# mLSTM heads: bias product, sample score, numerator and state products widened to all 128 rows and columns with zeros

## The diff under test

The operands of four kinds of matmul are made full size and padded with zeros: the ones row and the bias row (1 row to 128), the sample score with its values (64x64 to 128x128), the shifted query block of the numerator (64 columns to 128) and the sample keys of the state product (64 rows to 128). GpSimd writes the zeros, and semaphores (`bmo_g`, `one_g`, `kz_g`) order them before the writes of the data.

```diff
-        bmo = sbt("bmo", [1, 1024], BF16)
+        bmo = sbt("bmo", [128, 1024], BF16)
...
             e.memset(ones32, 1.0).then_inc(s["consts"])
+            e.memset(bmo, 0.0).then_inc(s["bmo_g"])
...
-                    e.dma_start(out=bmo, in_=prm[6:7, :]).then_inc(s["ld_bc"], 16)
+                    e.wait_ge(s["bmo_g"], 1)
+                    e.dma_start(out=bmo[0:1, :], in_=prm[6:7, :]).then_inc(s["ld_bc"], 16)
...
-        sxcs2 = pair((2, 64)); qTs2 = pair((2, 64)); kps2 = pair((256,), 64); vxs2 = pair((258,), 64); tos2 = pair((258,), 64)
+        sxcs2 = pair((2, 64)); qTs2 = pair((2, 64)); kps2 = pair((256,), 64); vxs2 = pair((258,)); tos2 = pair((258,), 64)
...
-        Z2 = pair((2, 124))
+        Z2 = pair((2, 188))
...
-        STms = AR.alloc(64, (64,), BF16); kx2 = pair((256,), 64)
+        STms = AR.alloc(128, (128,), BF16); kx2 = pair((256,))
...
-        mutok = msk[0:64, 0:256]; ntok = msk[0:16, 256:512]; oner = msk[0:1, 512:576].bitcast(BF16)
+        mutok = msk[0:64, 0:256]; ntok = msk[0:16, 256:512]; oner = msk[:, 512:576].bitcast(BF16)
...
-            e.memset(oner, 1.0)
+            e.memset(oner, 0.0).then_inc(s["one_g"])
+            e.memset(oner[0:1, :], 1.0)._wait_ge(s["one_g"], 1)
             for i in range(2):
-                e.memset(vxs2[i][:, 256:258], 1.0)
+                e.memset(vxs2[i], 0.0).then_inc(s["one_g"])
+                e.memset(vxs2[i][0:64, 256:258], 1.0)._wait_ge(s["one_g"], i + 2)
...
         def pool_m(e):
             e.wait_ge(s["pz_g"], 1)
             e.wait_ge(s["rm_v"], 1)
+            e.wait_ge(s["Us_p"], 32)
+            e.wait_ge(s["Sb_a"], 32)
+            e.memset(STms, 0.0)
+            e.memset(kx2[0], 0.0)
+            e.memset(kx2[1], 0.0).then_inc(s["kz_g"])
...
-                     rhs=bmo[0:1, hm * 256:(hm + 1) * 256].unsqueeze(1).to_broadcast([1, two, 256]), start=True, stop=False)
+                     rhs=bmo[:, hm * 256:(hm + 1) * 256].unsqueeze(1).to_broadcast([128, two, 256]), start=True, stop=False)
...
             if b == 0:
+                e.wait_ge(s["kz_g"], 1)
...
-                e.matmul(bN[0:64, 0:257], lhsT=STms, rhs=vxs2[hm % 2][:, 0:257], start=True, stop=False)
+                e.matmul(bN[:, 0:257], lhsT=STms, rhs=vxs2[hm % 2][:, 0:257], start=True, stop=False)
...
-                e.matmul(bN[0:64, 0:257], lhsT=Z2[r % 2][:, kc, 60 - 4 * b:124 - 4 * b], rhs=Cgq2[r % 2][:, kc, :], start=False, stop=(b == 15 and kc == 1))
+                e.matmul(bN[:, 0:257], lhsT=Z2[r % 2][:, kc, 60 - 4 * b:188 - 4 * b], rhs=Cgq2[r % 2][:, kc, :], start=False, stop=(b == 15 and kc == 1))
...
-            e.tensor_scalar(out=kx2[r % 2], in0=kps2[hm % 2], scalar1=rowm32[:, b:b + 1], scalar2=None, op0=ALU.mult).then_inc(s["kx_v"])
+            e.tensor_scalar(out=kx2[r % 2][0:64, :], in0=kps2[hm % 2], scalar1=rowm32[:, b:b + 1], scalar2=None, op0=ALU.mult).then_inc(s["kx_v"])
...
                     if bs_:
+                        e.wait_ge(s["kz_g"], 1)
...
-                        e.scalar_tensor_tensor(out=STms, in0=bank[0:64, 0:64], scalar=ectok[0:64, 16, bh:bh + 1], in1=smask, op0=ALU.mult, op1=ALU.mult).then_inc(s["St_v"])
+                        e.scalar_tensor_tensor(out=STms[0:64, 0:64], in0=bank[0:64, 0:64], scalar=ectok[0:64, 16, bh:bh + 1], in1=smask, op0=ALU.mult, op1=ALU.mult).then_inc(s["St_v"])
...
-                e.tensor_copy(out=vxs2[hm % 2][:, 0:256], in_=bank[0:64, 0:256]).then_inc(s["v_v"])
+                e.tensor_copy(out=vxs2[hm % 2][0:64, 0:256], in_=bank[0:64, 0:256]).then_inc(s["v_v"])
```

More of the change, by code:

```diff
@@ L128, in build_nc @@
         sems("ld_x0 ld_x1 ld_x2 ld_x3 ld_x4 ld_x5 ld_x6 ld_x7")
-        sems("consts setup_v setup_p lb silu ada_p mod_v xsq_a xr_g xn xT_p hT_v")
+        sems("consts setup_v setup_p lb silu ada_p mod_v xsq_a xr_g xn xT_p hT_v bmo_g")
         def x_rows(i):
@@ L1195, in build_nc @@
         sems("ld_wm ld_wmo ld_buf ld_n ld_C0 ld_C1 ld_C2 st_C0 st_C1 st_C2 st_oC st_ons st_oc")
-        sems("bufT_p bufT_v pz_g rm_v")
+        sems("bufT_p bufT_v pz_g rm_v one_g kz_g")
         sems("mu_p mz_p cv_p q_p k_p mo_p K_p V_p mA_p mO_p mU_p ns_p sr_p mT_p muT_p")
```

## The computation

```python
proj = jnp.dot(h, w_in) + b_in                       # mo is one part of it
...
def step(carry, inp):                                # per chunk; the samples are chunks of 4 tokens
    s = jnp.einsum('bthd,bjhd->btjh', qc, kc) * Dm
    num = inter[..., None] * jnp.einsum('bthk,bhkv->bthv', qc, C) + jnp.einsum('btjh,bjhv->bthv', s, vc)
    den = inter * jnp.einsum('bthk,bhk->bth', qc, nv) + jnp.sum(s, axis=2)
    h = num / jnp.maximum(jnp.abs(den), jnp.exp(-m_t))[..., None]
    C_new = dec[..., None, None] * C + jnp.einsum('bjh,bjhk,bjhv->bhkv', wC, kc, vc)
...
h_m = jax.nn.sigmoid(mo.astype(F32)).reshape(B, T, MLSTM_HEADS, MLSTM_DH) * h_m
```

## Where the time went without the edit

| | before |
|---|---|
| time, median of 3 runs | 984.39 us (982.74 to 1051.55) |
| span of the profiled execution, slowest core | 979.5 us |
| spans of the 8 cores | 966.2 to 979.5 us |
| mean granted TensorE clock, slowest core | 0.968 |
| TensorE busy | 845.5 us (86%), 6698 matmuls |
| VectorE, ScalarE, GpSimd busy | 607.9, 519.2, 252.8 us |
| chain that ended last | TensorE 58%, VectorE 12%, issue 12%, ScalarE 7%, GpSimd 5%, DMA 4% |

### One profiled run, no edit

One profiled execution on the slowest core, in us unless ns is written; L12 is line 12 of the kernel. 1 busy time (PEld: TensorE's weight loads), 2 busy tenths in 40 slices (PEclk: granted clock), 3 DMA queues, 4 the chain that ended last, 5 costly groups with the idle time before them and its releaser, 6 DMA issues.

```text
span 979.5 us, 21204 instructions; the slowest of 8 cores (966.2 to 979.5 us)
## 1 busy us (share of the span) xinstructions
PE 845.5 (86%) x6698; PEld 479.7 (49%) x6698; DVE 607.9 (62%) x1294; ACT 519.2 (53%) x1008; POOL 252.8 (26%) x388
## 2 busy tenths in 40 slices
PE   1378998999999897988996899888997999799996
PEld 1244755555565655654553455544554455344442
DVE  3276677766667767744675666664775566666654
ACT  2276849496876968445554355544553455222221
POOL 2161020404132241324333223320333333301000
PEclk9999999989999999998999999999999999899999
DMA  9997132526454365423345132622352666849643
GB/s 168 222 227 146 25 82 79 113 75 132 91 135 91 97 127 131 119 79 113 89 108 141 48 98 87 152 78 67 97 120 87 122 132 150 194 135 127 211 146 112
DMA packets 80088, 116.40 MB, mean 119 GB/s; under 512 B 6458, under 2 KB 64350, under 8 KB 77936
## 3 DMA queue, kind: packets, MB, share of 16 engines
q1 hardware_dynamic: 69600, 88.29, 31.2%
q0 software_dynamic: 9232, 26.24, 17.2%
q10 hardware_dynamic: 1152, 0.52, 0.2%
HBM read 105.46 MB, written 35.81 MB: 144 GB/s over the span
## 4 chain that ended last, share of the span: by engine, by line
PE 58%; DVE 12%; issue 12%; ACT 7%; POOL 5%; DMA 4%; DVEq 0%; another core or an unknown queue 0%; SPq 0%; ACTq 0%; POOLq 0%
DMA arena<-xp 4%; PE bD L2225 3%; PE bA L2225 3%; PE bA L544 3%; PE bB L2225 3%; PE bC L544 3%; PE bC L2225 3%; PE bD L1501 3%; PE bB L1501 2%; PE bB L544 2%; PE bA L1501 2%; DVE mixT L919 2%; PE bD L544 2%; PE bC L1501 2%; DVE arena L995 2%
## 5 line engine op out<-in xcount | busy, mean ns | idle before, releaser
L1943 DVE SCALAR_TENSOR_TENSOR arena<-arena,gbc,bUT 128x512 f32<-128x512 f32 x64 | 47.5, 742 | 58.9 <-PE bUT L1615 58.8
L1931 DVE SCALAR_TENSOR_TENSOR arena<-arena,gbc,bUT 128x514 f32<-128x514 f32 x60 | 44.8, 747 | 62.6 <-PE bUT L1594 62.5
L1795 ACT ACTIVATE arena<-arena 128x256 bf16<-128x256 f32 x64 | 26.7, 418 | 75.4 <-DVE arena L1936 75.4
L490 POOL TENSOR_TENSOR arena<-arena 64x1024 bf16<-64x1024 bf16 x8 | 15.1, 1884 | 189.5 <-DVE arena L1023 189.5
L1487 POOL TENSOR_TENSOR arena<-arena 128x4 f32<-128x4 f32 (+1 forms) x20 | 18.8, 940 | 137.5 <-DVE arena L1997 134.8
L1457 POOL TENSOR_TENSOR mixT<-arena 128x512 bf16<-128x512 f32 (+1 forms) x40 | 38.6, 986 | 59.7 <-DVE arena L2146 59.6
L995 DVE SCALAR_TENSOR_TENSOR arena<-arena,bUT 128x128 f32<-128x128 f32 x120 | 41.6, 347 | 18.1 <-PE bUT L594 7.6
L808 ACT ACTIVATE arena<-arena 128x128 bf16<-128x128 f32 x128 | 44.7, 396 | 11.2 <-DVE arena L995 8.4
L544 PE MATMUL bC<-hT,wbuf 128*128 128x512 bf16 (+1 forms) x216 | 47.6, 359 | 3.3 <-DVE hT L218 1.6
L544 PE MATMUL bA<-hT,wbuf 128*128 128x512 bf16 (+1 forms) x200 | 44.5, 360 | 6.6 <-DVE hT L218 2.5
L1432 POOL CAST arena<-arena 128x512 bf16<-128x512 f32 x64 | 39.6, 619 | 41.1 <-DMA arena<-sC 41.0
(11 more groups left out here) (490 smaller groups left out, 2172.6 us busy)
## 6 DMA issues: line engine op xcount, KB each, us to landing
arena<-sC SPq DMA_DIRECT2D x64, 256.0 KB, 2.9
oCs<-arena SPq DMA_DIRECT2D x64, 256.0 KB, 3.2
mixT<-rsd SPq DMA_DIRECT2D x8, 1056.0 KB, 7.3
wbuf<-xp SPq DMA_DIRECT2D x16, 512.0 KB, 4.3
wbuf<-w_h POOLq DMA_DIRECT2D x12, 512.0 KB, 7.1
ohs<-arena SPq DMA_DIRECT2D x6, 1024.0 KB, 5.2
arena<-xp SPq DMA_DIRECT2D x10, 512.0 KB, 12.2
hT<-w_out POOLq DMA_DIRECT2D x8, 512.0 KB, 10.1
```

The source lines that it names most:

```text
L1931: e.scalar_tensor_tensor(out=Cst, in0=Cst, scalar=gbc[:, 4 * (j - 1) + i, hm:hm + 1], in1=U, op0=ALU.mult, op1=ALU.add)._wait_ge(s["mU_p"] ...
L1943: e.scalar_tensor_tensor(out=Cin[r % 3], in0=Cin[r % 3], scalar=gbc[:, 16 + b, hm:hm + 1], in1=bUT.rearrange("p (a b) -> p a b", a=2)[:, : ...
```

## Measured

New time over old: 0.989, so faster.

The changed kernel takes 974.17 us (median of 4 runs, 970.72 to 977.32) against 984.38 us: the ratio is 0.989, 95% interval 0.9846 to 0.9934. It is faster by 1.1%, some 10 us, within the 2% band. The profiled execution took 973.89 us, its slowest core 972.3 us. Some executions fall into a slower state of the chip (one of the four of the kernel before, two of ten in each of the two experiments with small half-row products), and the medians and ratios here are those of the others.

A forecast was written before the change was run, and what follows sets the result against it. The prediction took TensorE, fed in program order, to bound the kernel where the change acts. It summed -3 us from the clock and +1 from the rest to 982 us, range 972 to 988.

The forecast's parts named there:

- TensorE, fed in program order, bounds the stretch: Where the change acts: TensorE is busy most of the mLSTM stretch, idling mainly for GpSimd's cast (11.9 us) and VectorE's update (8.6 us).
- Padding removes nothing from the array's time, 0 to 1 us: Padded products on TensorE: as many columns stream as before, so using all rows and columns is worth about 0 to 1 us.
- A wider weight load, 1 to 2 us: State product's weight load: exposed at most where TensorE waits for the cast, costing 1 to 2 us over 64 rounds.
- One to three stretches of low clock fewer, 2 to 5 us: TensorE's granted clock: one to three drops fewer, each giving back about 1.7 us, a gain of 2 to 5 us.
- fuller products: TensorE's thin stretches: whether the clock drops behind one may turn on how much of the array its products fill.
- Memsets and the new wait, 0 to 2 us: GpSimd's memsets at the start and before the mLSTM stage, and VectorE's wait before the first score: 0 to 2 us added.
- the strongest way to slower is a late hand-over: Hand-over from the HGRN2 stage: late memsets delay it and the array goes cold, costing 5 to 8 us, 991 us.
- The sum, 982 us with 972 to 988: Whole kernel: -3 us from the clock, +1 from the rest, giving 982 us, range 972 to 988.
- within 2%: Whole kernel: time changes by no more than 2% either way, chance 0.93.
- many clock drops avoided: mLSTM stretch, case faster than forecast: nearly all clock drops vanish and the kernel ends near 968 us.

## Afterwards

### Why the prediction was right in its range and wrong in its main term

The main cause of the 10 us is that TensorE no longer changes the shape of the array in use (its rows and columns) at the padded products. Between the first sample score and the last state product, here called the mLSTM stage, there were 276 such changes before and 47 after. A change holds back the next weight load, and where one went the step from start to start fell by 93 to 101 ns: from 209 to 114 ns from numerator to state product, from 317 to 216 from the bias product to the next. A small product of 16 columns added to the changed kernel shows it by itself: put on 64 rows instead of 128, with all else alike, it lengthened the steps around it by 94 and 86 ns, and the kernel took 976.87 us instead of 971.47. The mean span of the 8 cores, averaged over the runs, was 968.1 us instead of 962.6.

- *TensorE, fed in program order, bounds the stretch.* Right in the main. From the first numerator product of a round to the first gate product behind its bias product TensorE took 0.95 us before and 0.66 after, and the stage shrank by 12.3 us on the mean of the 8 cores (the mean core). But some 22 us of issue were gone, so issue on TensorE did not bound the whole of it.
- *Padding removes nothing from the array's time, 0 to 1 us.* This is the step that failed: it puts the changes of shape at nothing, and they were worth some 22 us of issue, and about 9 us of time by the stage with the clock's part taken out. The records of the padded products hardly changed, from 285 and 278 ns to 275 and 274. But the records overlap: one of 257 columns lasts 275 ns, while full products of this size start 109 ns apart. A gap of 93 ns between two starts disappears inside the overlap, and no row of TensorE's idle time showed it. The group rows of the weight loads did, before any change was made. In the kernel before, core 7, 445 to 860 us (busy us, mean ns, idle before them):

```profile
L1537 PEld LDWEIGHTS bA<-wbuf,hT 128*128 128x128 bf16 x128 | 11.9, 98 | 3.1 <-issue 1.8
L1612 PEld LDWEIGHTS bS<-arena 128*64 128x64 bf16 x124 | 8.7, 108 | 29.4 <-issue 27.5
L1615 PEld LDWEIGHTS bUT<-arena 64*128 64x128 bf16 x124 | 7.1, 94 | 21.1 <-issue 21.1
```

  The mark is 27.5 and 21.1 us of idle time put down to "issue" before the loads of the numerator (L1612) and state products (L1615), against 1.8 us before 128 loads of the gate's group. Not all of it is the price of a change: in the changed kernel 21.2 and 9.5 us are left. The Trainium skill, page "TensorEngine Tiling (Array Packing)", section "Tiling Modes", says: "Changing tiling mode (not just tile) drains the TensorE". The trace agrees in that the next load is held back to some 200 ns behind the last product's start; from it alone one cannot tell a drain from a load that is merely not let ahead.
- *A wider weight load, 1 to 2 us.* Wrong in sign. The product meant is the numerator, which the prediction calls the state product. Its load of 64 columns took 108 ns and that of 128 takes 97 ns.
- *One to three stretches of low clock fewer, 2 to 5 us.* Near. On the mean core the time at 0.5 of the full clock (1.2 of 2.4 GHz) inside the stage fell from 27.7 to 21.8 us, at most 3 us of gain. The reason offered, fuller products, is not borne out: with all large products full and only the small one on 64 rows the half clock was back at 26.9 us, while with two such products it was 22.6. What moves it is not settled; it scatters between the cores of one execution by more than these differences.
- *Memsets and the new wait, 0 to 2 us; the strongest way to slower is a late hand-over.* Right in size, and the hand-over did not cost the 5 to 8 us feared. The stage starts 1.5 us later on the mean core, and 0.9 to 1.9 us later in every variant with the padding's memsets; the new memset at the start takes 0.95 us, and the three ahead of the first round some 0.7 us, behind which the cast waits 3.47 us for its DMA anyway. GpSimd's timeline after:

```profile
435.55 0.20 POOL L1443 MEMSET arena<- 128x128 bf16 x1
435.69 0.32 POOL L1444 MEMSET arena<- 128x256 bf16 x1
435.94 0.31 POOL L1445 MEMSET arena<- 128x256 bf16 x1
436.20 0.19 POOL L1434 COPY arena<-arena 128x2 bf16<-128x2 bf16 x1
436.37 0.30 POOL L1435 TENSOR_SCALAR arena<-arena,gbc 128x8 bf16<-128x8 bf16 x1
440.15 0.61 POOL L1436 CAST arena<-arena 128x512 bf16<-128x512 f32 x1 [3.47 <-DMA arena<-sC]
```

- *The sum, 982 us with 972 to 988.* The time, 974.17 us, fell into the lower part of the range, and "within 2%" came true; but the gain was 10 us and not 2.4, because the term of the changes of shape was missing. That the range held the time was luck: its lower part stood for many clock drops avoided, and the clock gave 3 us at most.

Why only 9 of some 22 us arrive, the clock aside, is shown in part: TensorE then stands in waits that it had covered before. The steps from other products into a round summed to 28.4 us before and 29.1 after on the mean core, although 6 us of changes had gone from them; the longest waits there are for GpSimd's cast of the state. The waits of TensorE after, core 7, 445 to 850 us (who waited for whom, us in total, times, longest):

```profile
PE bS L1622 <- POOL arena L1436: 12.7, 14, 1.7
PE bO L1591 <- DVE arena L2045: 6.4, 10, 2.9
PE bUT L1625 <- DVE arena L1941: 4.5, 13, 0.7
```

Before, the first of these was 11.9 us in 9 waits. The other steps at the changed products shrank: numerator to state product by 6.5 us, out of a round by 5.3, out of and into the bias product by 3.4 and 1.8, together 17.0 us. The stage shrank by 12.3, and where the other 4 us went was not traced.

### What to carry to other kernels

Where small products stand among full ones, count the changes of rows and columns in use, not the size of the products: here each change costs some 95 ns of issue, of which less than half reached the end, and zeros that make a 64-row, 64-column or one-row product full cost nothing in its own time; the memsets and waits that they need started the stage 1.5 us later. With the rounds alone padded the kernel took 973.27 us, as with the whole change, so pad where most changes are first. Where padding is not possible, put products of the same shape side by side: a second small half-row product behind the first added 25 ns to the steps, not another 190. In the time of the kernel that difference could not be shown. To find such costs, read the distance from start to start and the idle time of the weight loads; the durations of overlapping matmul records hide them.

### What the runs showed of the hardware

- A change between 128, 64 and 1 rows, or 128 and 64 columns, delays the next weight load to some 200 ns behind the start of a product of 256 or 257 columns; the step grows from 109 to 202 ns (from 216 to 309 or 317 behind one of 512 columns). The product starts 2 to 4 ns behind its load.
- The price hardly depends on the size of the odd product: one of 16 columns on 64 rows paid 94 ns on its way in and 86 on its way out. A second one of the same shape added 25 ns.
- The load of 64 columns of weights took 108 ns in the mean, that of 128 took 97. The Trainium skill, page "TensorE: Matmul & The Clock Gate", section "LDWEIGHTS (loading the stationary operand)", has the time go with the number of columns; these records do not show that, and the measurement decides.
